# Conditioning units spread over FFNs and projections, gate tiles of the index stage and the sample steps moved, last output tiles reordered

## The chip, the cores and the metric

One core of a Trainium2 chip runs the whole program. The metric is the device time of one execution in microseconds; the median of several runs is compared. All data is 32-bit float, all weights lie in HBM and each is read once per execution.

## What is computed

Two layers of a transformer-like block, run for 256 prompt tokens and 8 x 16 sample tokens together (384 columns), model width 1024. Cut to what matters here:

```python
for l in range(DEPTH):                                   # DEPTH = 2
    mod = (silu(c) @ w_ada[l] + b_ada[l])                # 9 vectors of 1024 for each of 9 conditions
    h = rmsnorm(x, norm_g[l, 0]) * (1 + mod[:, 1]) + mod[:, 0]
    x = x + 0.5 * mod[:, 2] * rmsnorm(swiglu(h, ffn_w_in[l, 0], ffn_w_out[l, 0]), norm_g[l, 1])
    h = rmsnorm(x, norm_g[l, 2]) * (1 + mod[:, 4]) + mod[:, 3]
    h, state = token_mixing(h, ...)    # one projection w_in, three attentions, three gates, w_branch, w_out
    x = x + mod[:, 5] * rmsnorm(h, norm_g[l, 3])
    h = rmsnorm(x, norm_g[l, 4]) * (1 + mod[:, 7]) + mod[:, 6]
    x = x + 0.5 * mod[:, 8] * rmsnorm(swiglu(h, ffn_w_in[l, 1], ffn_w_out[l, 1]), norm_g[l, 5])
```

The condition c has nine rows (one prompt, eight samples), so `mod` is small, but w_ada is 1024 x 9216 per layer: 37.7 MB, read from HBM like any other weight.

## The kernel before, in words

Each engine has its own program, written out by hand, and the engines meet only in semaphores. TensorE's order is the order of its code. SyncE (SP) issues nearly all loads, in the order of its code too: where it waits for a semaphore, every later load waits with it.

**Conditioning units.** w_ada is cut into 18 units of 512 columns per layer, 36 in all, numbered `a`. A unit is `ada_unit` (line 605): 32 matmuls with the nine conditions as the stationary side, on a weight block of 128 x 8 x 512 (2.10 MB, two DMAs of 1024 KB, source line 337). Its sums are copied to `AR`, TensorE turns them with one transpose (`ada_turned`), and with the bias added they land in `MOD[l]`; `coefficients` then folds the norm gains in and raises `coef_ready`, for which the norms wait. Units 0 to 3 run at the start. Before, units 4 to 17 lie in layer 0's first FFN and 18 to 35 in its second: behind the FFN's pairs in `ADA_IN`, and behind the blocks of its output stage. There is one buffer for a unit's weights, `ADA`; its load is issued when the unit before has been summed (`acc_ready`).

**FFN.** `swiglu_in` makes 22 pairs of 128 hidden channels (gate and up). Three are plain, the other 19 use a Strassen-like scheme with seven products (line 683). Weights come through `RING`, two slots of 16 KB per partition, one block for two pairs. `swiglu_out` makes 6 of the 8 output tiles by the same scheme (line 730), then the last two plainly, for the first half of the columns at line 786 and the second half at line 795. Each of the last two tiles sums over two weight blocks, `half` 0 and 1; the second can be asked for only when the last product of line 730 has freed its slot.

**Projections.** `project(n)` (line 841) makes 30 tiles: block `i` of w_in (1.57 MB) is used by the three tiles 3i to 3i+2, from i = 2 on. SP asks for block i when `p_ready` says that block i-2 is used up:

```python
else:
    sp.wait_ge(p_ready, l * 30 + 3 * (i - 1))
```

ScalarE copies each tile out of PSUM. Then come q and k turned (`L907`), the indexer, the prompt's attention and 24 sample steps.

**Gate tiles.** The 24 tiles of the merge gates (`gate_tile`, line 895; 8 matmuls of 384 columns) depend on little and are strewn over the stages behind: 3 to 5 and 6, 7 (`GATE_INDEX`, `GATE_SCORE`) in the indexer, 8 to 16 in the prompt's attention, 17 to 23 in the sample steps of `GATE_STEP`. In a sample step TensorE turns the keys of step s+2 (line 1017), makes a gate tile if there is one, multiplies the values of step s-1 (line 1047) and makes the scores of step s+1 (line 1057); VectorE runs the softmax or the scan and, in the steps of `ROUND_S`, two or one rounds of choosing the top keys.

Of the kernel before, what the change touches and what calls it, by code (L numbers as in the profile page):

```python
# [42 lines left out]
NC = 9  # L43
# [21 lines left out]
GATE_STEP = dict(zip((0, 1, 2, 3, 5, 12, 19), range(17, 24)))  # L65
# [12 lines left out]
ADA_IN = [3, 5, 6, 8, 9, 11, 12, 14, 15, 17, 18, 20]  # L78
ADA_LAST = [17, 35]
# [25 lines left out]
def program(nc, t):  # L105
    with ExitStack() as ctx:
# [65 lines left out]
        ADA = qr(8192, KD * 512).rearrange("p (k w) -> p k w", w=512)  # L172
        ADA_FIRST = [RING[:, 0:4096], RING[:, 4096:8192], qr(8192, 4096), big(4096, 4096)]
# [149 lines left out]
        def _(sp):  # L323
# [53 lines left out]
            def next_ada(l, f, n):  # L377

                a = ADA_LAST[f] + 1 - (N_ADA, N_ADA - N_ADA_FIRST)[f == 0] + n
                if l == 0 and a <= ADA_LAST[f]:  # L380
                    sp.wait_ge(acc_ready, a)
                    ada_weights(ADA, a, ada_full)

            def swiglu_weights(l, f):


                gu = l * 44 + f * 22
                n_ada = 0
                if l == 0 and f:
                    sp.wait_ge(y_ready[1], 16)  # L390
                next_ada(l, f, 0)
                for n in range(PAIRS):
                    if n % 2 == 1:
                        i = (n - 1) // 2
                        sp.wait_ge(gu_ready, gu + n + 1)
                        if 1 <= i <= 8:
                            load_in(l, f, i + 2)
                        elif i > 8:
                            load_out(l, f, 0, i - 9)
                    if n in ADA_IN:  # L400
                        n_ada += 1
                        next_ada(l, f, n_ada)
                for blk in range(6):
                    mp, half = divmod(blk, 2)
                    if half == 0:
                        sp.wait_ge(half_used, l * 8 + f * 4 + mp + 1)
                    else:
                        sp.wait_ge(y_ready[1], (3 * l + 2 * f) * KD + 2 * mp + 2)
                    load_out(l, f, mp + 1, half)
                    n_ada += 1  # L410
                    next_ada(l, f, n_ada)
# [34 lines left out]
            for l in range(DEPTH):  # L446
# [5 lines left out]
                for i in range(N_PROJ):  # L452
# [44 lines left out]

                for g in range(1, 4):
                    gates(g)
# [70 lines left out]
        def _(pe):  # L570
# [48 lines left out]
            def ada_in_turn(a, bank=6, col=0):  # L619
                pe.wait_ge(ada_full, 32 * (a - N_ADA_FIRST + 1))  # L620
                ada_unit(ADA, bank, col)

            def swiglu_in(l, f):
# [3 lines left out]
                a = (N_ADA_FIRST, N_ADA)[f]  # L627
# [41 lines left out]
                for p in range(PLAIN, PAIRS):  # L669
# [32 lines left out]
                    if l == 0 and p in ADA_IN:  # L702
# [3 lines left out]
                        a += 1  # L706

            def swiglu_out(l, f):
                b = 3 * l + 2 * f
                a = (N_ADA_FIRST, N_ADA)[f] + len(ADA_IN)  # L710
                pending = None
# [3 lines left out]
                for mp in range(SEVEN_OUT):  # L715
                    n = fn * SEVEN_OUT + mp
                    for half in range(2):
# [29 lines left out]
                        if pending is not None:  # L747
                            ada_turned(pending)
                            pending = None
# [21 lines left out]
                        if l == 0 and a <= ADA_LAST[f]:  # L771
                            pe.wait_ge(mod_free, a + 1)
                            ada_in_turn(a, 7, P)
                            pending = a
                            a += 1
# [3 lines left out]
                for m in range(2):  # L779
                    pe.wait_ge(po_taken, taken - 1 + m)  # L780
                    for half in range(2):
                        if m == 0:
                            full(l, rs[half])
                        w = ring(l, rs[half], k2, 256)
# [3 lines left out]
                    mm.then_inc(y_ready[0], 1)  # L788
                    if m == 0 and pending is not None:
                        ada_turned(pending)  # L790
# [18 lines left out]
                if l == 0:  # L809
                    pe.wait_ge(mod_free, ADA_LAST[f] + 2)  # L810
# [16 lines left out]
            for l in range(DEPTH):  # L827
# [37 lines left out]
                for n in GATE_FIRST:  # L865
# [5 lines left out]
                    mm.then_inc(gate_ready, 1)  # L871
                for n in range(2, 30):
                    project(n)
                    if n == 20:
# [9 lines left out]
                pe.wait_ge(p_free, l * 30 + 30 + 3)  # L884

# [258 lines left out]
        def _(act):  # L1144
# [26 lines left out]
            def modulate_prompt(e, g, ks):  # L1171

                l, i = divmod(e, 3)
                act.wait_ge(coef_ready, (1, 2, 3, 4, 4, 4)[e])
# [49 lines left out]
            def take_ffn(l, f):  # L1224
# [3 lines left out]
                act.wait_ge(coef_ready, (2, 3, 3, 4, 4, 4)[b])  # L1228
# [35 lines left out]
            for l in range(DEPTH):  # L1264
# [15 lines left out]

                def take_gate(n, bank):
# [17 lines left out]
                for n in GATE_FIRST:  # L1299
                    take_gate(n, (4, 5, 3)[n])  # L1300
                for n in range(2, 30):
                    projected(n)
                    if n == 11:
# [78 lines left out]
                for n in range(6):  # L1382
# [87 lines left out]
                act.wait_ge(coef_ready, (2, 3, 3, 4, 4, 4)[b])  # L1470
# [57 lines left out]
        def _(dve):  # L1528
# [81 lines left out]
            def ada_rows(a, col=None):  # L1610
                dve.wait_ge(acc_ready, a + 1)
                V.tensor_copy(AR[:, :], PS[:, 6, 0:P] if col is None else PS[:, 7, col:col + P]).then_inc(ar_ready, 1)
# [23 lines left out]
            def swiglu_in(l, f):  # L1636

                gu = l * 44 + f * 22
                a = (N_ADA_FIRST, N_ADA)[f]
# [33 lines left out]
                for p in range(PAIRS):  # L1673
# [31 lines left out]
                    if l == 0 and p in ADA_IN:  # L1705
# [7 lines left out]
                if l == 0 and f == 0:  # L1713
                    coefficients(0, ((0, 1), (1, 0)), a - 1)
# [37 lines left out]
            def swiglu_out(l, f):  # L1752

                b = 3 * l + 2 * f
                a = (N_ADA_FIRST, N_ADA)[f] + len(ADA_IN)
                pending = None
# [5 lines left out]
                for q in range(2 * SEVEN_OUT):  # L1762
                    mp, half = divmod(q, 2)
                    if pending is not None:
                        ada_rows(pending, P)
                    if q + 1 < 2 * SEVEN_OUT:
                        out_weight_sums(l, f, q + 1)
                    if pending is not None:
                        ada_columns(pending)
                        pending = None  # L1770
                    if l == 0 and a <= ADA_LAST[f]:
                        pending = a
                        a += 1
# [25 lines left out]
                if pending is not None:  # L1799
                    ada_rows(pending, P)  # L1800
                    ada_columns(pending)
                if l == 0:
                    coefficients(f, (((1, 1), (2, 0), (2, 1)), [(i, z) for i in range(3) for z in range(2)])[f], ADA_LAST[f])
# [60 lines left out]
            for l in range(DEPTH):  # L1864
# [30 lines left out]
                reverse_scan(RSTD[0:NH, 0:NPROMPT - 1], VAR[0:NH, 1:NPROMPT], ZERO[0:NH, 1:NPROMPT], 0).then_inc(g_ready, 1)  # L1895

# [250 lines left out]
```

## Time and profile before

| what | value |
|---|---|
| median of 3 runs | 2592.48 us (2592.31 to 2592.51) |
| the profiled execution | 2593.86 us, its span 2592.0 us |
| TensorE matmul busy | 2457.0 us, 95% |
| TensorE weight load busy | 2049.7 us, 79% |
| VectorE busy | 1187.8 us, 46% |
| ScalarE busy | 565.3 us, 22% |
| granted TensorE clock, mean | 0.974 |
| HBM read | 377.66 MB, 149 GB/s over the span |

The span is the time from the first to the last recorded instruction; the profiled execution's own time is 1.9 us longer. A busy share of 95% does not say how fast the engine works: matmuls at the lower clock count as busy too. Layer 0 fills 0 to about 1359 us, layer 1 the rest; the first FFN of layer 0 runs from 42 to 397 us, its projections from 401 to 575 us, indexer and prompt attention to 717 us, sample steps to 889 us, its second FFN from 985 to 1352 us. Layer 1 repeats this without conditioning units.

### The profile page before, as it was taken

How to read it: one execution, taken by the hardware profiler on the slowest of the kernel's cores; microseconds unless marked ns; L12 is line 12 of the kernel's file. 1: busy time of each engine (PE TensorE's matmuls, PEld its weight loads, DVE VectorE, ACT ScalarE, POOL GpSimd, SP SyncE). 2: the span in 40 equal slices, each digit the busy share in tenths (PEclk: the TensorE clock that was granted, in tenths of full speed). 3: DMA queues.
4: the chain of work that ended last, by engine and by line, in shares of the span. 5: the costliest groups of instructions: out<-in, count | busy, mean ns of one | idle time of the engine just before them, and what ended most of it. 6: DMA issues, size and time to landing. Idle time of an engine off the chain costs nothing.

```text
span 2592.0 us, 40797 instructions
## 1 busy us (share of the span) xinstructions
PE 2457.0 (95%) x16820; PEld 2049.7 (79%) x16820; DVE 1187.8 (46%) x2626; ACT 565.3 (22%) x1250; POOL 62.9 (2%) x100
## 2 busy tenths in 40 slices
PE   7999999999998899999999999999999899999998
PEld 6999997655656579999989999865556565899997
DVE  3455522203667435556326664221056764256642
ACT  3000013113544312000122001220235332310011
POOL 0000000000012100000000000000000120000000
PEclk8999999999999899999999999999999998999999
DMA  8465532541269534556651333324323693413332
GB/s 302 163 228 209 174 114 70 148 146 62 87 212 290 189 116 142 208 209 215 214 195 63 107 122 105 123 71 140 106 86 135 208 305 126 161 66 110 111 110 70
DMA packets 299561, 389.91 MB, mean 150 GB/s; under 512 B 33678, under 2 KB 245386, under 8 KB 299379
## 3 DMA queue, kind: packets, MB, share of 16 engines
q1 hardware_dynamic: 281538, 339.52, 39.2%
q0 software_dynamic: 10752, 38.93, 4.8%
q10 hardware_dynamic: 7088, 8.87, 0.9%
q8 instruction: 134, 2.20, 0.4%
q14 instruction: 49, 0.39, 0.0%
HBM read 377.66 MB, written 9.62 MB: 149 GB/s over the span
## 4 chain that ended last, share of the span: by engine, by line
PE 85%; DMA 6%; DVE 4%; ACT 2%; SPq 1%; issue 1%; ACTq 0%; DVEq 0%
PE PS L683 24%; PE PS L730 12%; PE PS L841 12%; PE PS L895 9%; PE PS L1088 4%; DMA QR<-w_ada 3%; PE PS L610 3%; PE PS L666 3%; PE PS L650 2%; PE PS L795 2%; PE PS L786 2%; PE PS L1110 2%; PE PS L1102 2%; PE PS L1047 2%; PE PS L1017 1%; PE PS L1057 1%
## 5 line engine op out<-in xcount | busy, mean ns | idle before, releaser
L841 PE MATMUL PS<-RING,H 128*128 128x384 f32 (+1 forms) x960 | 307.2, 482 | 0.0
L841 PEld LDWEIGHTS PS<-RING,H 128*128 128x128 f32 x960 | 181.8, 190 | 121.0 <-issue 0.6
L895 PE MATMUL PS<-H,RING 128*128 128x384 f32 x672 | 231.5, 500 | 8.4 <-ACT QR L1389 8.4
L683 PE MATMUL PS<-OT,RING 128*128 128x192 f32 x1216 | 222.5, 326 | 0.0
L683 PE MATMUL PS<-H,RING 128*128 128x192 f32 x1216 | 215.5, 331 | 0.0
L683 PE MATMUL PS<-OT,QR 128*128 128x192 f32 x1216 | 210.0, 326 | 0.0
L683 PEld LDWEIGHTS PS<-H,RING 128*128 128x128 f32 x1216 | 200.6, 192 | 5.9 <-issue 5.7
L895 PEld LDWEIGHTS PS<-H,RING 128*128 128x128 f32 x672 | 128.2, 195 | 95.5 <-issue 9.8
L683 PEld LDWEIGHTS PS<-OT,RING 128*128 128x128 f32 x1216 | 201.8, 190 | 0.0
L683 PEld LDWEIGHTS PS<-OT,QR 128*128 128x128 f32 x1216 | 199.7, 190 | 0.0
L1216 ACT ACTIVATE QR<-QR 128x384 f32<-128x384 f32 x76 | 39.7, 523 | 509.2 <-DVE QR L1697 509.2
L683 PE MATMUL PS<-H,QR 128*128 128x192 f32 x608 | 111.2, 326 | 0.0
L683 PEld LDWEIGHTS PS<-H,QR 128*128 128x128 f32 x608 | 100.9, 190 | 0.0
L1088 PE MATMUL PS<-OT,RING 128*128 128x384 f32 x288 | 97.8, 504 | 1.0 <-DVE OT L2006 1.0
L1047 PE MATMUL PS<-QR 128*32 128x128 f32 (+1 forms) x1440 | 75.9, 297 | 21.7 <-DVE QR L2012 21.4
L1697 DVE TENSOR_TENSOR QR<-PS,QR 128x384 f32<-128x384 f32 x76 | 42.4, 558 | 116.7 <-PE PS L683 116.7
L730 PE MATMUL PS<-BIG,RING 128*128 128x192 f32 x528 | 90.5, 327 | 0.0
L1088 PEld LDWEIGHTS PS<-OT,RING 128*128 128x128 f32 x288 | 56.7, 198 | 41.3 <-issue 4.0
L1047 PEld LDWEIGHTS PS<-QR 128*32 128x32 f32 (+1 forms) x1440 | 51.4, 116 | 47.6 <-issue 43.8
L730 PEld LDWEIGHTS PS<-BIG,RING 128*128 128x128 f32 x528 | 86.0, 190 | 1.4 <-issue 1.4
L610 PE MATMUL PS<-QR,CT 128*32 128x128 f32 x2112 | 69.8, 288 | 18.2 <-DMA QR<-w_ada 18.1
L1017 PE MATMUL PS<-IDENT,QKT 128*128 128x128 f32 x576 | 76.9, 287 | 6.0 <-ACT QR L1440 4.0
(269 smaller groups left out, 3597.6 us busy)
## 6 DMA issues: line engine op xcount, KB each, us to landing
RING<-ffn_w_in SPq DMA_DIRECT2D x80, 1024.0 KB, 7.2
QR<-w_ada SPq DMA_DIRECT2D x66, 1024.0 KB, 9.0
RING<-w_in SPq DMA_DIRECT2D x64, 768.0 KB, 6.0
RING<-ffn_w_out SPq DMA_DIRECT2D x32, 768.0 KB, 4.7
RING<-ffn_w_out SPq DMA_DIRECT2D x32, 640.0 KB, 5.6
QKT<-cache_sb_k SPq DMA_DIRECT2D x16, 768.0 KB, 5.8
QR<-cache_sb_v POOLq DMA_DIRECT2D x16, 768.0 KB, 5.0
QKT<-cache_fox_k SPq DMA_DIRECT2D x16, 768.0 KB, 6.0
```

Of the source, the lines that this page charges most:

```text
L610: mm = pe.matmul(PS[32 * j:32 * j + 32, bank, col:col + P], CT[:, k, :], w[:, k, j * P:(j + 1) * P], start=(k == 0), stop=(k == KD - 1))
L650: pe.matmul(PS[:, 2 * p + part, 0:HALF], w[:, k, part * 256 + jj * P:part * 256 + (jj + 1) * P], H[:, k, GROUP[0]], start=(k == 0), stop=( ...
L666: mm = pe.matmul(PS[:, 2 * p + part, GROUP[1]], w[:, k, part * 256 + jj * P:part * 256 + (jj + 1) * P], H[:, k, GROUP[1]], start=(k == 0), ...
L683: mm = pe.matmul(PS[:, bank, GROUP[g]], a[:, k, :], x[:, k, :], start=(k == 0), stop=(k == 3))
L730: mm = pe.matmul(PS[:, bank, 0:HALF], a[:, k, :], x[:, k, :], start=(half == 0 and k == 0), stop=(half == 1 and k == kn - 1))
L786: mm = pe.matmul(PS[:, m, 0:HALF], w[:, k, m * P:(m + 1) * P], HID[:, half * k2 + k, GROUP[0]], start=(half == 0 and k == 0), stop=(half = ...
L795: mm = pe.matmul(PS[:, m + 2, 0:HALF], w[:, k, m * P:(m + 1) * P], HID[:, half * k2 + k, GROUP[1]], start=(half == 0 and k == 0), stop=(ha ...
L841: mm = pe.matmul(PS[:, n % 3, 0:width], H[:, k, tt * P:(tt + 1) * P], w[:, k, :], start=(k == 0), stop=(k == KD - 1))
L895: mm = pe.matmul(PS[:, bank, 0:T], w[:, k, (n % 3) * P:(n % 3 + 1) * P], H[:, k, :], start=(k == 0), stop=(k == KD - 1))
L1017: mm = pe.transpose(PS[:, a, c * P:(c + 1) * P], KC[:, s % 3, c, a * P:(a + 1) * P], IDENT[:, :])
L1047: mm = pe.matmul(PS[32 * a:32 * a + 32, 7, 0:P], PTS[0:n, c, a * 32:(a + 1) * 32], VC[0:n, s % 2, c, a * P:(a + 1) * P], start=(c == 0), s ...
L1088: mm = pe.matmul(PS[:, n, 0:T], w[:, 3 * n + k, m * P:(m + 1) * P], OT[:, 3 * n + k, :], start=(k == 0), stop=(k == NPAIR - 1))
```

## The change

It has four parts.

1. Conditioning units. `ADA_PAIR` says behind which pairs they stand: six in the first FFN of layer 0, four in its second, six in the first FFN of layer 1, none in output stages. The other sixteen stand in the projections, eight in each layer, behind the tiles of `ADA_TILE`, with a buffer of their own, `ADAP`, in `BIG`. There the copy to `AR` and the bias add are ScalarE's. `coefficients` is called at other places, six times in all.
2. Index stage: gate tile 6 and tile 7 each start when ScalarE has taken the first prompt scores (`relu_ready` 1) and no longer wait for the relu of the head two before.
3. Sample steps: gate tiles 21, 22 and 23 move from steps 5, 12 and 19 to steps 4, 6 and 15.
4. Last output tiles, first half of the columns: the loop over the two weight blocks is now outside and that over the two tiles inside.

```diff
-GATE_STEP = dict(zip((0, 1, 2, 3, 5, 12, 19), range(17, 24)))
+GATE_STEP = dict(zip((0, 1, 2, 3, 4, 6, 15), range(17, 24)))
...
-ADA_IN = [3, 5, 6, 8, 9, 11, 12, 14, 15, 17, 18, 20]
-ADA_LAST = [17, 35]
+ADA_PAIR = {(0, 0): (4, 7, 10, 13, 16, 19), (0, 1): (5, 9, 13, 17), (1, 0): (4, 7, 10, 13, 16, 19), (1, 1): ()}
+ADA_BASE = {(0, 0): N_ADA_FIRST, (0, 1): N_ADA, (1, 0): N_ADA + N_ADA_FIRST, (1, 1): 2 * N_ADA}
+ADA_TILE = (6, 9, 12, 15, 18, 21, 24, 27)
+COEF_NORM, COEF_GAIN = (1, 2, 3, 4, 5, 6), (2, 3, 3, 5, 6, 6)
...
+        ADAP = big(5120, KD * 512).rearrange("p (k w) -> p k w", w=512)
...
+            def proj_ada(l, n):
+
+                a = l * N_ADA + N_ADA - len(ADA_TILE) + n
+                sp.wait_ge(acc_ready, a)
+                ada_weights(ADAP, a, ada_full)
...
+                    if i == 1:
+                        proj_ada(l, 0)
+                    elif i >= 4:
+                        proj_ada(l, i - 3)
...
+                proj_ada(l, 7)
                 for g in range(1, 4):
                     gates(g)
...
-                for m in range(2):
-                    pe.wait_ge(po_taken, taken - 1 + m)
-                    for half in range(2):
-                        if m == 0:
-                            full(l, rs[half])
-                        w = ring(l, rs[half], k2, 256)
+                for half in range(2):
+                    full(l, rs[half])
+                    w = ring(l, rs[half], k2, 256)
+                    for m in range(2):
+                        if half == 0:
+                            pe.wait_ge(po_taken, taken - 1 + m)
                         for k in range(k2):
...
+                a, pending = l * N_ADA + N_ADA - len(ADA_TILE), None
                 for n in range(2, 30):
                     project(n)
+                    if pending is not None:
+                        ada_turned(pending)
+                        pending = None
+                    if n in ADA_TILE:
+                        pe.wait_ge(mod_free, a + 1)
+                        pe.wait_ge(ada_full, 32 * (a - N_ADA_FIRST + 1))
+                        ada_unit(ADAP, 7, P)
+                        pending = a
+                        a += 1
...
                     if h >= 2:
+                        pe.wait_ge(relu_ready, l * 6 + 1)
+                        gate_tile(GATE_SCORE[h - 2], h - 2, 0)
                         pe.wait_ge(relu_ready, l * 6 + (h + 1))
-                        gate_tile(GATE_SCORE[h - 2], h - 2, 0)
...
+                def conditioned(a):
+
+                    m = a % N_ADA * 4
+                    act.wait_ge(mod_ready, a + 1)
+                    begin()
+                    for j in range(4):
+                        ins = A(MOD[l][:, m + j, :], PS[:, 7, 32 * j:32 * j + NC], ACT.Identity, bias=BG[l][:, m + j:m + j + 1])
+                        if j < 3:
+                            link(ins)
+                    ins.then_inc(mod_free, 1)
...
-                        if n in (3, 4):
-                            take_gate(GATE_SCORE[n - 3], n - 3)
+                        if n in (2, 4):
+                            take_gate(GATE_SCORE[n // 2 - 1], n // 2 - 1)
...
+                coefficients(l, ((1, 1), (2, 0), (2, 1)), (l + 1) * N_ADA - 1)
```

How this moves instructions is read off each engine's list. On SP, in layer 0's projections, the loads that stand between block 2 of w_in (the one of 324 and 6 columns) and block 6; in brackets what the first of them waits for. Before:

```order
L345 DMA RING<-w_in 128x8x324 [waits p_ready]
L345 DMA RING<-w_in 128x8x6
L345 DMA RING<-w_in 128x4x384 [waits p_ready]
L345 DMA RING<-w_in 128x4x384
L345 DMA RING<-w_in 128x4x384 [waits p_ready]
L345 DMA RING<-w_in 128x4x384
L473 DMA QR<-cache_fox_logf 128x8x6 x4
L476 DMA OT<-cache_dsa_kidx 128x8x64 x4
```

and after the change:

```order
L348 DMA RING<-w_in 128x8x324 [waits p_ready]
L348 DMA RING<-w_in 128x8x6
L348 DMA RING<-w_in 128x4x384 [waits p_ready]
L348 DMA RING<-w_in 128x4x384
L348 DMA RING<-w_in 128x4x384 [waits p_ready]
L348 DMA RING<-w_in 128x4x384
L340 DMA BIG<-w_ada 128x4x512 [waits acc_ready]
L340 DMA BIG<-w_ada 128x4x512
L483 DMA QR<-cache_fox_logf 128x8x6 x4
L486 DMA OT<-cache_dsa_kidx 128x8x64 x4
```

Behind block 4 now stands the load of the layer's second projection unit; the pattern "block, then unit" repeats for blocks 5 to 9. On TensorE, the same stretch, tiles 2 to 29 (8 matmuls each; L880 and L882 are small transposes behind tile 20). Before:

```order
L841 MATMUL PS<-RING,H 128x384 x32
L841 MATMUL PS<-RING,H 128x330 x24
L841 MATMUL PS<-RING,H 128x384 x96
L880 MATMUL PS<-IDENT,QR 48x128 x4
L882 MATMUL PS<-IDENT,LF 6x128 x2
L841 MATMUL PS<-RING,H 128x384 x72
```

and the first part of it after the change, up to the second unit and its turn (L621 is the unit, L628 the turn):

```order
L841 MATMUL PS<-RING,H 128x384 x32
L841 MATMUL PS<-RING,H 128x330 x8
L621 MATMUL PS<-BIG,CT 32x128 x32
L841 MATMUL PS<-RING,H 128x330 x8
L628 MATMUL PS<-IDENT,AR 128x128
L841 MATMUL PS<-RING,H 128x330 x8
L841 MATMUL PS<-RING,H 128x384 x8
L621 MATMUL PS<-BIG,CT 32x128 x32
L841 MATMUL PS<-RING,H 128x384 x8
L628 MATMUL PS<-IDENT,AR 128x128
```

The first unit stands behind tile 6, the second behind tile 9, so one tile lies between the end of tile 8, when block 4 is asked for, and the second unit. In the index stage TensorE's list changes in its waits. L965 (after: L977) are the indexer's scores of the samples, heads 0 and 1 in one row; L895 (L906) the gate tiles 6 and 7. Before:

```order
L965 MATMUL PS<-QR 32x264 x15
L895 MATMUL PS<-H,RING 128x384 [waits slot_full1,relu_ready]
L895 MATMUL PS<-H,RING 128x384 x7
L965 MATMUL PS<-QR 32x264 x8
L895 MATMUL PS<-H,RING 128x384 [waits relu_ready]
L895 MATMUL PS<-H,RING 128x384 x7
L965 MATMUL PS<-QR 32x264 x8
```

After the change:

```order
L977 MATMUL PS<-QR 32x264 x15
L906 MATMUL PS<-H,RING 128x384 [waits slot_full1,relu_ready]
L906 MATMUL PS<-H,RING 128x384 x7
L977 MATMUL PS<-QR 32x264 [waits relu_ready]
L977 MATMUL PS<-QR 32x264 x7
L906 MATMUL PS<-H,RING 128x384 [waits relu_ready]
L906 MATMUL PS<-H,RING 128x384 x7
```

The order of the tiles is the same; the wait for the relu of heads 0 and 1 now stands on the scores, behind the gate tile and not ahead of it.

## Rows read from the trace of the kernel before

**Rows 1.** The page, section 4: share of the chain that ended last, by engine.
```profile
PE 85%; DMA 6%; DVE 4%; ACT 2%; SPq 1%; issue 1%; ACTq 0%; DVEq 0%
```

**Rows 2.** The waits of TensorE: us in total, times, longest us.
```profile
PE PS L610 <- DMA QR<-w_ada: 18.1, 6, 3.4
...
PE PS L786 <- DMA RING<-ffn_w_out: 10.6, 4, 2.9
```

**Rows 3.** The chain in order of time, first FFN: start us, us, what.
```profile
104.43 1.93 PE PS L610 x64
...
118.72 1.95 PE PS L610 x64
120.67 9.30 PE PS L683 x56
...
184.50 2.51 PE PS L610 x64
187.01 10.37 PE PS L683 x56
```

**Rows 4.** SP's queue in the first FFN: start us, us, what it issued.
```profile
104.46 0.99 SPq L345 DMA_DIRECT2D RING<-ffn_w_in  x2
```

**Rows 5.** The chain: first pair and output stage's start, three FFNs.
```profile
74.94 9.10 PE PS L683 x56
...
286.10 13.65 PE PS L730 x84
...
1018.71 9.10 PE PS L683 x56
...
1232.85 13.65 PE PS L730 x84
...
1392.60 172.90 PE PS L683 x1064
```

**Rows 6.** SP's queue in layer 0's projections: blocks 4 and 5 asked for.
```profile
465.94 0.92 SPq L345 DMA_DIRECT2D RING<-w_in  x2
...
481.42 0.92 SPq L345 DMA_DIRECT2D RING<-w_in  x2
```

**Rows 7.** Loads in four short windows: KB each, median us to landing.
```profile
RING<-ffn_w_in SPq DMA_DIRECT2D x2, 1024.0 KB, 6.4
...
QR<-w_ada SPq DMA_DIRECT2D x2, 1024.0 KB, 6.2
...
RING<-w_in SPq DMA_DIRECT2D x2, 768.0 KB, 5.4
...
RING<-w_in SPq DMA_DIRECT2D x2, 768.0 KB, 6.9
```

**Rows 8.** The chain at last output tiles, FFN 1 layer 0, FFN 2 layer 1.
```profile
371.94 10.99 PE PS L786 x66
...
2542.33 5.89 DMA RING<-ffn_w_out
2548.27 12.41 PE PS L786 x66
```

**Rows 9.** TensorE in the index stage, timeline: start, us, what, idle before.
```profile
608.18 1.99 PE L965 MATMUL PS<-QR 128*32 128x264 f32 x32
...
614.35 7.83 PE L895 MATMUL PS<-H,RING 128*128 128x384 f32 x16 [4.18 <-ACT QR L1389]
...
623.14 5.43 PE L895 MATMUL PS<-H,RING 128*128 128x384 f32 x16
```

**Rows 10.** TensorE's key turns in sample steps 4, 8, 12 and 13.
```profile
754.15 1.48 PE L1017 MATMUL PS<-IDENT,QKT 128*128 128x128 f32 x12
...
788.23 1.48 PE L1017 MATMUL PS<-IDENT,QKT 128*128 128x128 f32 x12
...
808.80 1.48 PE L1017 MATMUL PS<-IDENT,QKT 128*128 128x128 f32 x12
...
818.28 1.48 PE L1017 MATMUL PS<-IDENT,QKT 128*128 128x128 f32 x12
```

More of the change, by code:

```diff
@@ L377, in next_ada @@
             def next_ada(l, f, n):
-                a = ADA_LAST[f] + 1 - (N_ADA, N_ADA - N_ADA_FIRST)[f == 0] + n
-                if l == 0 and a <= ADA_LAST[f]:
+                a = ADA_BASE[l, f] + n
+                if n < len(ADA_PAIR[l, f]):
                     sp.wait_ge(acc_ready, a)
                     ada_weights(ADA, a, ada_full)
+            def proj_ada(l, n):
+                a = l * N_ADA + N_ADA - len(ADA_TILE) + n
+                sp.wait_ge(acc_ready, a)
+                ada_weights(ADAP, a, ada_full)
             def swiglu_weights(l, f):
@@ L388, in swiglu_weights @@
                 n_ada = 0
-                if l == 0 and f:
-                    sp.wait_ge(y_ready[1], 16)
+                if ADA_PAIR[l, f] and f:
+                    sp.wait_ge(y_ready[1], (3 * l + 2) * KD)
                 next_ada(l, f, 0)
@@ L399, in swiglu_weights @@
                             load_out(l, f, 0, i - 9)
-                    if n in ADA_IN:
+                    if n in ADA_PAIR[l, f]:
                         n_ada += 1
@@ L617, in ada_turned, with ada_in_turn @@
                 pe.transpose(PS[:, 7, 0:P], AR[:, :], IDENT[:, :]).then_inc(mod_ready, 1)
-            def ada_in_turn(a, bank=6, col=0):
+            def ada_in_turn(a):
                 pe.wait_ge(ada_full, 32 * (a - N_ADA_FIRST + 1))
-                ada_unit(ADA, bank, col)
+                ada_unit(ADA)
             def swiglu_in(l, f):
@@ L626, in swiglu_in @@
                 gu = l * 44 + f * 22
-                a = (N_ADA_FIRST, N_ADA)[f]
+                a = ADA_BASE[l, f]
                 pending = None
@@ L701, in swiglu_in @@
                         pending = None
-                    if l == 0 and p in ADA_IN:
+                    if p in ADA_PAIR[l, f]:
                         pe.wait_ge(u2_ready, n + 1)
@@ L787, in swiglu_out @@
                                            start=(half == 0 and k == 0), stop=(half == 1 and k == k2 - 1))
-                    mm.then_inc(y_ready[0], 1)
-                    if m == 0 and pending is not None:
-                        ada_turned(pending)
+                        if half == 1:
+                            mm.then_inc(y_ready[0], 1)
                 for half in range(2):
@@ L884, in _ @@
                 pe.wait_ge(p_free, l * 30 + 30 + 3)
+                pe.wait_ge(mod_free, a + 1)
                 def gate_tile(n, bank, taken):
@@ L1300, in _ @@
                     take_gate(n, (4, 5, 3)[n])
+                a, pending = l * N_ADA + N_ADA - len(ADA_TILE), None
                 for n in range(2, 30):
                     projected(n)
+                    if pending is not None:
+                        conditioned(pending)
+                        pending = None
+                    if n in ADA_TILE:
+                        act.wait_ge(acc_ready, a + 1)
+                        A(AR[:, :], PS[:, 7, P:2 * P], ACT.Copy).then_inc(ar_ready, 1)
+                        pending = a
+                        a += 1
                     if n == 11:
@@ L1638, in swiglu_in @@
                 gu = l * 44 + f * 22
-                a = (N_ADA_FIRST, N_ADA)[f]
+                a = ADA_BASE[l, f]
                 pending = None
@@ L1704, in swiglu_in @@
                         pending = None
-                    if l == 0 and p in ADA_IN:
+                    if p in ADA_PAIR[l, f]:
                         ada_rows(a)
@@ L1712, in swiglu_in @@
                         out_weight_sums(l, f, 0)
-                if l == 0 and f == 0:
-                    coefficients(0, ((0, 1), (1, 0)), a - 1)
+                if f == 0:
+                    coefficients(l, ((0, 1), (1, 0)), a - 1)
+                elif l + 1 < DEPTH:
+                    coefficients(l + 1, ((0, 0),), a - 1)
                 dve.wait_ge(gu_free, gu + 25)
@@ L1763, in swiglu_out @@
                     mp, half = divmod(q, 2)
-                    if pending is not None:
-                        ada_rows(pending, P)
                     if q + 1 < 2 * SEVEN_OUT:
                         out_weight_sums(l, f, q + 1)
[L1768 to L1773, printed above, removed]
                     if half == 0:
@@ L1798, in swiglu_out @@
                     scale_y(b, m)
[L1799 to L1803, printed above, removed]
             def boundary(b):
```

28 lines of the change are left out of this document (7 added, 21 removed).

## The prediction

> **What bounds the kernel now.** I read the page's head and chain first [rows 1]: of the span of 2592.0 us TensorE carries 85% of the chain that ends last, DMA 6%. So whatever makes TensorE wait, or makes it run slower, adds to the time nearly one for one, and only waits of TensorE are there to be won. The list of waits names two that this change touches [rows 2]: conditioning units waiting for w_ada, 18.1 us in six waits of at most 3.4 us, and the last output tiles waiting for their second weight block, 10.6 us in four. Then I read the chain in order of time inside the first FFN [rows 3]: a unit takes 1.93 us, and where two units stand one pair apart the second waits for its own load. Last I looked at the projections, where the change puts sixteen units: 28 tiles run there without a gap, a new weight block is asked for every 15.5 us, that is three tiles of 5.16 us [rows 6].
>
> **Units in the FFNs (less wait).** Before, 24 units lie between pairs of layer 0's two FFNs and 8 in its output stages; after, 16 lie between pairs (6, 4 and 6), 16 in the projections, none in the output stages. The count of units does not change, so their own 1.93 us and the turn after each cost the same in either place: zero net, with 2 us either way kept for it. What goes is what comes on top. The 19 sevens-pairs of a FFN without units take 172.90 us, those of FFN 1 of layer 0 take 286.10 - 74.94 = 211.2 us, those of FFN 2 1232.85 - 1018.71 = 214.1 us [rows 5]. Twelve units each are worth 12 x (1.93 + 0.2 + 0.1) = 26.8, where 0.2 is pair 9.30 against pair 9.10 [rows 3, 5] and 0.1 the turn, by the few hundredths over 9.10 between two pairs. Excess: 211.2 - 172.9 - 26.8 = 11.5 and 214.1 - 172.9 - 26.8 = 14.4, together 26 us: 18.1 us of waits and 8 us of TensorE running at half clock after some of them. After the change units are three or four pairs (28 us) apart and the longest load here, from the issue of the weight block ahead of it to the unit's start, took 118.72 - 104.46 = 14.3 us [rows 3, 4]. So no wait is left: **-26 us**.
>
> **Units in the projections (new wait).** Follow the SP queue. Block i of w_in is asked for when tile 3i-4 is done, and only behind it stands the load of unit i-3, whose matmuls come after tile 3i-3. So SP issues 1.57 MB of w_in and 2.10 MB of w_ada together, and TensorE wants the latter one tile, 5.16 us, later. This holds for units 1 to 6 of each layer (tiles 9, 12, ... 24). Unit 0 is loaded during the end of the FFN, unit 7 as soon as unit 6 is done with three tiles to go, 15.5 us: no wait for these two. How long is the load? The nearest row is the same shape in the FFN: 2.10 MB of ffn_w_in, then 2.10 MB of w_ada, 14.3 us from first issue to the unit. The w_in pair is smaller and lands after 5.4 us instead of 6.4 us [rows 7], so 13.2 us by that; by bytes 14.3 x 3.67 / 4.19 = 12.5. I take 13.0. Wait per unit 13.0 - 5.16 = 7.8 us. For unit 2 the dsa_v rows are stored at the same time and w_in lands at 6.9 instead of 5.4 [rows 7], +1.5; for unit 5 about 1 us of transposes after tile 20 helps, -1. Per layer 6 x 7.8 + 0.5 = 47.3, both layers **+95 us**. Bounds: no less than 12 x 6.5 = 78, no more than 12 x 9 = 108. Nothing covers it: TensorE's queue is in order, behind the unit stand the next tiles, and tiles there are on the chain. ScalarE takes over the copy and the four small bias adds of each unit; it is busy for 22% of the span and has one copy of half a microsecond to do per tile, so some 1.5 us more every third tile is hidden: 0. VectorE now waits for the last unit before it clears QIP; that clearing waits for stores which end after the last tile anyway: 0.
> The Trainium skill (DMA: Bandwidth & Descriptors, "Where 436 GB/s comes from") holds that HBM to SBUF loads are bound near 358 GB/s for one core, and its "Anatomy of one DMA" a fixed part of about 2 us. That estimate gives 12.2 us for the two loads, a wait of 7.1 and about 85 us in place of my 95.
>
> **The clock after these waits.** After the wait before 118.72, about 3 us, the unit took 1.95, unharmed; after the next, shorter one it took 2.51 and its pair 10.37 instead of 9.30, a loss of 1.65 [rows 3]; after 4.18 us a gate tile took 7.83 against 5.43, a loss of 2.4 [rows 9]. These are stretches at or partly at the lower of the two levels, 1.2 GHz for 2.4. A wait of 7.8 us is nearer the last; I take 2.2 each, 12 x 2.2 = **+26 us**, bounds 0 and 34. The Trainium skill (TensorE: Matmul & The Clock Gate, "Part 1: The HAM clock gate") says that an array left idle for long enough returns to 1.2 GHz and needs sustained work to come back; it speaks against the change, and by it the zero price is excluded, the low end being 12 x 1.65 = 20.
>
> **Last output tiles.** Before, half 0 of tile 6 (3.6 us) ran, then TensorE waited for the second block; after, half 0 of both tiles (7.2 us) runs first. The block lands 5.9 us after its issue is done, itself 0.4 us behind the last product [rows 8], so it is there at 6.3. The waits of 10.6 us go [rows 2], and so does the slow restart: 66 records took 12.41 us in two of the four places and 10.99 in the others [rows 8], against 10.8 for 66 at 3.6 per 22, 3.6 in all. **-14 us**. If block landing slips past 7.2, the difference comes back.
>
> **Score stage.** Gate tile 6 used to wait until ScalarE had taken the third scores, 4.18 us idle, then took 7.83 us at low clock; tile 7 followed after scores 2 [rows 9]. Now tile 6 starts at about 610.1, in that idle time and at full clock, and ends at 615.3, so scores 2 start at 615.3 and not at 622.1. Tile 7 and scores 3 follow; VectorE's two choices and one sum per head take 3 us, less than a tile. The prompt stage starts 6.8 us earlier, per layer 7, **-14 us**. Bounds 8 and 15: VectorE's chain is the next to be late.
>
> **Sample steps.** Steps without a tile take (808.80 - 788.23) / 4 = 5.1 us each, step 12 with one 818.28 - 808.80 = 9.5 [rows 10]. Steps 5 and 12 lose their tile; step 4 and step 6, where TensorE now waits for VectorE's choosing, take one. So steps 4 to 7, now 788.23 - 754.15 = 34.1 us for one tile, should take 9.5 + 5.1 + 9.5 + 5.1 = 29.2 for two. 4.9 + 4.4 there, and from 19 to 15 some 1.5; against it the K, V and bias loads of these steps, which now are asked for sooner. Per layer 8, **-16 us**, bounds 0 and 24 (both layers). Tile 21 needs its weights one step earlier, at about 755; SP asks for them right after step 3's turn, some 9 us before: just in time, and a microsecond late at worst.
>
> **Sum.** -26 + 95 + 26 - 14 - 14 - 16 = +51 us on a span of 2592.0: 2643. The profiled execution took 2593.86, 1.9 over its span, and the median of the runs is 2592.48, 1.4 below that: about **2643** for the median.
>
> **Rivals.**
> A, the likeliest (0.70): as above, with its own bounds 2618 to 2668.
> B (0.12): the clock does not fall in the twelve waits, as at 118.72 [rows 3]: 2643 - 26 = 2617, with the waits at their lower bound 2600. Only that one row speaks for it.
> C (0.08), the other side: the wait is no longer than in the FFN now, 3 us, because the unit's load does not trail the w_in block but shares the engines with it and the block lands late instead, where it has two tiles to spare. Then 12 x 3 = 36 in place of 95, and no slow restart: 2643 - 59 - 26 = 2558. The other terms sum to -70, so it decides below a wait of 5.8 us without the clock loss and of 3.6 with it. Against it: 2.10 MB with nothing ahead lands 6.2 us after its issue [rows 7], already 1.5 to 2 us too late, and sharing with 1.57 MB more can only lengthen that.
> D (0.10): the waits come as told, but gate moves and output tiles bring half of their 44 us or less, since the loads of the sample steps are late in their place: 2665, with none of it 2687.
> No change needs waits of 78, no clock loss and the gains at their upper ends (78 - 26 - 14 - 15 - 24 = -1): 0.05, out of B (0.03) and C (0.02). Faster is the rest of C, 0.06; slower 0.89. Within 0.2%, 5 us, is what a measurement here cannot tell from no change. Eight times in ten: 2610 to 2668, which leaves out C, the lowest of B and the upper end of D.
>
> **What would show it.** In the profile after: projection units on TensorE each preceded by an idle of 7 to 9 us ended by w_ada, six per layer, about 95 us in the list of waits; none before FFN units; granted clock below 1 in the projections; the stage from tile 2 to 29 about 143 + 17 + 47 + 13 = 220 us long; no wait of the last output tiles; gate tile 6 in 5.3 us, not 7.8. I am wrong if the w_ada loads land within 6 us of the block's issue, or if the sample steps give back more than 24 us per layer.

## The result, and the profile after

The changed kernel takes 2637.54 us (median of 4 runs, 2635.56 to 2639.47) against 2592.49 us for the kernel before; the ratio is 1.017, 95% interval 1.0153 to 1.0188. It is slower by 45 us. The forecast was 2643 us with a range of 2610 to 2668.

The list of TensorE's waits of the changed kernel (us in total, times, longest) begins thus:

```profile
PE PS L621 <- DMA BIG<-w_ada: 92.0, 12, 9.5
PE PS L1059 <- DVE QR L2033: 19.4, 22, 2.7
```

L621 is the unit (L610 before), BIG the projections' buffer. The two waits of [rows 2] are no longer in the list; one of twelve times and 92 us, more than five times the unit wait of before, has come. Where these twelve stand is seen in the timeline of TensorE in layer 0's projections (start us, us, what, idle before):

```profile
424.42 1.95 PE L621 MATMUL PS<-BIG,CT 128*32 128x128 f32 x64
...
448.94 3.43 PE L621 MATMUL PS<-BIG,CT 128*32 128x128 f32 x64 [8.19 <-DMA BIG<-w_ada]
452.30 5.43 PE L841 MATMUL PS<-RING,H 128*128 128x384 f32 x16
...
477.46 3.64 PE L621 MATMUL PS<-BIG,CT 128*32 128x128 f32 x64 [9.31 <-DMA BIG<-w_ada]
481.04 6.25 PE L841 MATMUL PS<-RING,H 128*128 128x384 f32 x16
...
560.33 3.64 PE L621 MATMUL PS<-BIG,CT 128*32 128x128 f32 x64 [6.84 <-DMA BIG<-w_ada]
...
607.11 1.96 PE L621 MATMUL PS<-BIG,CT 128*32 128x128 f32 x64
```

Unit 0 (424.42) and unit 7 (607.11) find their weights loaded and take 1.95 us. The others wait 6.8 to 9.3 us here (6.1 to 9.5 in layer 1), then take 3.4 to 3.6 us, and most of the next tiles are slow too (6.25 us at 481.04 against 5.43). That this is the clock, the windows view shows directly (stretch, its length, then busy us of PE, PEld, DVE, ACT, POOL with counts, granted clock, DMA share, GB/s):

```profile
477.50:481.00 3.50, 3.50 (x64) 3.15 (x64) 0.00 (x0) 0.00 (x0) 0.00 (x0) 0.50 0.02 5
```

The whole unit runs at a granted clock of 0.50, the lower of the two levels; in the work before the wait (460 to 463 us) it was 1.00. SP's queue of the same stretch, to be read beside [rows 6]:

```profile
463.03 0.92 SPq L348 DMA_DIRECT2D RING<-w_in  x2
463.99 1.37 SPq L340 DMA_DIRECT2D BIG<-w_ada  x2
...
492.59 0.92 SPq L348 DMA_DIRECT2D RING<-w_in  x2
493.55 1.32 SPq L340 DMA_DIRECT2D BIG<-w_ada  x2
```

The block asked for at 463.03 and the unit's load behind it lead to the unit's start at 477.46, 14.4 us later; a block is now asked for every 29.6 us here where it was every 15.5. What the stage costs as a whole the same view shows, one row for each layer:

```profile
399.40:632.10 232.70, 182.37 (x1030) 115.00 (x1029) 21.04 (x44) 34.96 (x96) 0.00 (x0) 0.90 0.48 151
1695.70:1928.80 233.10, 184.75 (x1029) 116.15 (x1028) 21.05 (x44) 35.13 (x96) 0.00 (x0) 0.88 0.47 151
```

The same stretch, from tile 2 to gate tile 3, of the kernel before, in the same view:

```profile
431.90:587.30 155.40, 152.07 (x510) 91.03 (x509) 20.36 (x41) 24.82 (x56) 0.00 (x0) 1.00 0.45 132
```

77 us more per layer, with the mean granted clock down from full to 0.9. The other changes are read from the chain (start us, us, what). In the first FFN, to be compared with [rows 5], and at its last output tiles, with [rows 8]:

```profile
74.96 18.20 PE PS L694 x112
...
261.02 75.08 PE PS L741 x462
336.10 14.30 PE PS L789 x88
```

The pairs, with six units in place of twelve, take 186.1 us instead of 211.2, with no wait; all 88 records of the last tiles run in one piece. In the index stage (timeline of TensorE, with [rows 9]):

```profile
652.96 1.99 PE L977 MATMUL PS<-QR 128*32 128x264 f32 x32
654.88 5.43 PE L906 MATMUL PS<-H,RING 128*128 128x384 f32 x16
660.24 1.10 PE L977 MATMUL PS<-QR 128*32 128x264 f32 x16
```

Gate tile 6 follows the scores at once and at full speed. And in the sample steps, the turns of steps 4, 5, 6 and 8, with [rows 10]:

```profile
792.27 1.47 PE L1029 MATMUL PS<-IDENT,QKT 128*128 128x128 f32 x12
...
801.76 1.48 PE L1029 MATMUL PS<-IDENT,QKT 128*128 128x128 f32 x12
806.62 1.47 PE L1029 MATMUL PS<-IDENT,QKT 128*128 128x128 f32 x12
...
820.98 1.48 PE L1029 MATMUL PS<-IDENT,QKT 128*128 128x128 f32 x12
```

Stage by stage, from the starts of these pieces in both chains (the spans are 2592.0 and 2635.9):

| stage | layer 0 | layer 1 |
|---|---|---|
| first FFN, pairs | -25.1 | +13.2 (six units came) |
| its output to tile 2 | -7.4 | -4.6 |
| projections, from tile 2 | +77.3 | +77.7 |
| index and prompt stages | -6.7 | -6.7 |
| sample steps | -12.1 | -9.2 |
| branches and output | +0.6 | -0.6 |
| second FFN, pairs | -32.5 | 0.0 |
| its output to the next stage | -15.6 | -4.5 |

The sum is +43.8 us, all but 0.1 us of the difference of the spans.

### The profile page after: what moved, and what is told of

The parts are those of the page before. It is cut to its first block, busy times and chain, and to the rows that moved or that the text cites. A ratio compares the mean times of both kernels' runs of the same rounds, so it can differ in the third digit from the quotient of the medians.

```text
span 2635.9 us, 40877 instructions
## 1 busy us (share of the span) xinstructions
PE 2452.4 (93%) x16820; PEld 2047.2 (78%) x16820; DVE 1179.1 (45%) x2594; ACT 585.3 (22%) x1330; POOL 62.9 (2%) x100
## 4 chain that ended last, share of the span: by engine, by line
PE 85%; DMA 8%; DVE 2%; ACT 2%; SPq 1%; issue 1%; ACTq 0%; POOL 0%; DVEq 0%; POOLq 0%
PE PS L694 26%; PE PS L741 11%; PE PS L841 9%; PE PS L906 8%; DMA BIG<-w_ada 5%; PE PS L1100 4%; PE PS L621 3%; PE PS L677 3%; PE PS L661 2%; PE PS L789 2%; PE PS L797 2%; PE PS L1122 2%; PE PS L1114 2%; PE PS L1059 1%; PE PS L1029 1%; PE PS L1069 1%
## 5 line engine op out<-in xcount | busy, mean ns | idle before, releaser
L841 PE MATMUL PS<-RING,H 128*128 128x384 f32 (+1 forms) x960 | 320.2, 491 | 0.0
L906 PE MATMUL PS<-H,RING 128*128 128x384 f32 x672 | 224.9, 489 | 0.0
L694 PEld LDWEIGHTS PS<-H,RING 128*128 128x128 f32 x1216 | 198.0, 190 | 3.5 <-issue 3.2
L906 PEld LDWEIGHTS PS<-H,RING 128*128 128x128 f32 x672 | 124.6, 190 | 83.7 <-issue 4.7
L621 PE MATMUL PS<-BIG,CT 128*32 128x128 f32 x1088 | 53.3, 377 | 92.0 <-DMA BIG<-w_ada 92.0
L621 PEld LDWEIGHTS PS<-BIG,CT 128*32 128x32 f32 x1088 | 47.0, 154 | 101.2 <-issue 101.0
```

Source lines behind the costliest of these rows:

```text
L621: mm = pe.matmul(PS[32 * j:32 * j + 32, bank, col:col + P], CT[:, k, :], w[:, k, j * P:(j + 1) * P], start=(k == 0), stop=(k == KD - 1))
L694: mm = pe.matmul(PS[:, bank, GROUP[g]], a[:, k, :], x[:, k, :], start=(k == 0), stop=(k == 3))
L841: mm = pe.matmul(PS[:, n % 3, 0:width], H[:, k, tt * P:(tt + 1) * P], w[:, k, :], start=(k == 0), stop=(k == KD - 1))
L906: mm = pe.matmul(PS[:, bank, 0:T], w[:, k, (n % 3) * P:(n % 3 + 1) * P], H[:, k, :], start=(k == 0), stop=(k == KD - 1))
```

## The experiments

The theory, as the prediction had it: the time is lost because SP asks for a unit's weights one tile before TensorE uses them, and every such wait is followed by a stretch at the lower clock; the other three parts give back 44 us. The rivals: the two streams of loads cannot both be served in the projections; the slow units have another cause than the clock; the smaller parts gave nothing, or their gains come from something else.

**Early load.** SP asks for units 1 to 6 before it waits for the w_in block's slot, that is as soon as the unit before is summed, with three tiles to go.

```diff
                     r = R_PROJ + i
+                    if i >= 4:
+                        proj_ada(l, i - 3)
                     if i == 0:
...
                     if i == 1:
                         proj_ada(l, 0)
-                    elif i >= 4:
-                        proj_ada(l, i - 3)
```

> The changed kernel, but SP issues the load of projection unit j (1 to 6) ahead of its wait for the w_in block, so as soon as unit j-1 is summed; nothing else differs. Theory: the twelve waits exist only because the load is asked for one tile before its use. With three tiles (15.5 us) ahead of it, none is left: 92 us of waits and about 28 us of slow restarts go, 2637.5 becomes about 2517, 0.97 of the kernel before. Rival (two streams of loads in the projections compete, so w_in comes late instead): w_in waits appear in the list and the time stays above 2560.

Measured: 2519.73 us (2518.18 to 2521.34), ratio to the kernel before 0.973 (0.9697 to 0.9763). The windows view of the projections of layer 0:

```profile
399.20:572.20 173.00, 169.67 (x1030) 104.43 (x1029) 21.06 (x44) 34.76 (x96) 0.00 (x0) 1.00 0.65 204
```

No unit waits any more, the granted clock is full again, and the stage takes 173.0 us: the 155.4 of before and 8 x 2.2 us for eight units. Nothing is left over, so the copy and the bias adds that ScalarE took over cost nothing either, as the prediction assumed. The DMA engines move 204 GB/s there, and the only wait for w_in that TensorE's list still has is one of 0.4 us at a gate tile, so the two streams can be served side by side. This moves 118 us by the place of six loads per layer in SP's queue.

The kernel before took 2593.91 us beside this kernel and the next three, and 2592.49 beside the changed kernel. Differences of medians between such groups of runs are therefore known to a few microseconds only, and the traces are the second witness. From tile 2 to the turn of q and k, both layers added, they show:

| kernel | us |
|---|---|
| before (no units there) | 287.5 |
| changed kernel | 442.4 |
| early load | 322.6 |
| unit's load first | 372.2 |
| one tile later | 367.0 |
| filler | 429.9 |

For the early load that is 119.8 us less than the changed kernel, beside the 118 of the medians.

**Unit's load first.** Both loads asked for at the same moment as in the changed kernel, w_ada ahead of w_in.

```diff
+                    if i >= 4:
+                        proj_ada(l, i - 3)
                     kind = PROJ[i]
```

> The changed kernel with the two loads swapped at the same moment: unit's w_ada first, w_in block behind it. If half of the wait is queueing behind the w_in block, the unit's load lands 7 to 8 us after tile 3i-4 and the wait falls from 7.7 to 2 to 3 us each, 12 x 5 = 60 us less, and 2637 becomes about 2570, with few of the slow restarts gone. If both loads share the engines evenly and order means little, the wait stays above 6 us and the time above 2615.

Measured: 2566.55 us (2563.07 to 2570.63), 71 us less than the changed kernel. The waits, and the loads of a short window in layer 0's projections (KB each, median us to landing):

```profile
PE PS L621 <- DMA BIG<-w_ada: 38.1, 12, 4.8
...
BIG<-w_ada SPq DMA_DIRECT2D x2, 1024.0 KB, 6.4
RING<-w_in SPq DMA_DIRECT2D x2, 768.0 KB, 9.5
```

Order matters: the unit's load now lands after 6.4 us and the block after 9.5. In the changed kernel it was the other way round. The same unit, in the window 434 to 448, has 10.5 us for its load and 5.8 for the block; for the next one, at 477.46, with the stores of dsa_v beside it, the view reads:

```profile
BIG<-w_ada SPq DMA_DIRECT2D x2, 1024.0 KB, 11.8
RING<-w_in SPq DMA_DIRECT2D x2, 768.0 KB, 6.9
```

So of the mean wait of 92.0 / 12 = 7.7 us, 4.5 were queueing behind the block; 38.1 / 12 = 3.2 remain because one tile (5.16 us) is shorter than a unit's load (6.4 us) even when nothing is ahead. The expectation had put the remaining wait at 2 to 3 us. The waits account for 54 of the 71 us; the rest is slow restarts that are gone: five of the twelve units now run in 1.95 us.

**One tile later.** The units stand one tile later, the loads are asked for as before.

```diff
-ADA_TILE = (6, 9, 12, 15, 18, 21, 24, 27)
+ADA_TILE = (7, 10, 13, 16, 19, 22, 25, 28)
```

> The changed kernel with each projection unit one tile later (tiles 7, 10, ... 28), loads issued as before. Theory: the load takes 12.8 us from the block's issue whatever TensorE does, so the wait shrinks by one tile, 5.2 us, to about 2.6 us: 12 x 5.2 = 62 us less, 2575; and since short waits here cost either nothing or 1.65 us in restarts, up to 15 us more, 2560 to 2575. Rival (TensorE's own reads slow the load, or the wait is of another cause): less than 40 us gained.

Measured: 2563.76 us (2560.25 to 2564.99), 74 us less. The waits in total, and in the chain two of the loads with the units behind them:

```profile
PE PS L621 <- DMA BIG<-w_ada: 33.8, 12, 4.3
...
457.42 13.08 DMA BIG<-w_ada
470.64 3.54 PE PS L621 x64
481.07 11.81 DMA BIG<-w_ada
493.02 1.95 PE PS L621 x64
```

The wait fell by (92.0 - 33.8) / 12 = 4.9 us each, one tile of 5.16 nearly; the loads are as long as they were (12.79 and 11.61 us for the same two in the changed kernel's chain). Five of the twelve shorter waits are followed by a slow unit (3.54 at 470.64), seven are not (1.95 at 493.02).

**Filler.** Ahead of each of the twelve waits TensorE repeats the eight matmuls of the last tile into a bank that is free there; nothing reads them.

```diff
                     if n in ADA_TILE:
+                        if n in ADA_TILE[1:7]:
+                            pe.wait_ge(gate_taken, l * 24 + 3)
+                            fw = ring(l, R_PROJ + PROJ_ORDER[n][0], KD, MIX)
+                            for k in range(KD):
+                                pe.matmul(PS[:, 3, 0:MIX], H[:, k, 0:P], fw[:, k, :], start=(k == 0), stop=(k == KD - 1))
```

> The changed kernel with eight matmuls of the last tile repeated into an unused bank ahead of each of the twelve waits (5.2 us of work whose result nobody reads). The load lands when it lands, so the filler costs nothing by itself and the wait recorded falls to 2.5 us. If the extra 2.3 us after each wait is the lower clock, it falls away in most places and the time drops by 15 to 28 us, to about 2615. If the slow unit has another cause (its weights' first read, the load still running), the time stays at 2637.

Measured: 2625.56 us (2624.46 to 2628.98), 12 us less than the changed kernel although TensorE does 62 us of work more; the stage is 12.5 us shorter in the traces. This is under the 15 us that I had put as the least, so the claim "in most places" was too strong: five of the twelve units run in 1.95 us, seven do not. The units in the timeline, layer 0:

```profile
447.17 3.52 PE L621 MATMUL PS<-BIG,CT 128*32 128x128 f32 x64 [2.52 <-DMA BIG<-w_ada]
475.84 3.64 PE L621 MATMUL PS<-BIG,CT 128*32 128x128 f32 x64 [4.19 <-DMA BIG<-w_ada]
504.37 3.04 PE L621 MATMUL PS<-BIG,CT 128*32 128x128 f32 x64 [3.09 <-DMA BIG<-w_ada]
531.40 2.78 PE L621 MATMUL PS<-BIG,CT 128*32 128x128 f32 x64 [2.50 <-DMA BIG<-w_ada]
558.17 1.96 PE L621 MATMUL PS<-BIG,CT 128*32 128x128 f32 x64 [1.58 <-DMA BIG<-w_ada]
583.03 1.95 PE L621 MATMUL PS<-BIG,CT 128*32 128x128 f32 x64 [1.96 <-DMA BIG<-w_ada]
```

Where the idle time is down to 2 us the unit is fast, with the same load just landed in the same buffer: the slowness belongs to the idle time ahead of the unit, not to its data. Where 2.5 us or more are left, it is still partly or wholly slow, though TensorE had worked up to that wait. The granted clock says the same: 0.50 over the unit at 475.84, 0.68 over the one at 531.40, 1.00 over the one at 558.17.

**Each small part undone.** Three kernels put back one part each: the gate tiles of the sample steps, the waits of the index stage, the loops of the last output tiles.

```diff
-GATE_STEP = dict(zip((0, 1, 2, 3, 4, 6, 15), range(17, 24)))
+GATE_STEP = dict(zip((0, 1, 2, 3, 5, 12, 19), range(17, 24)))
```

> The changed kernel with the gate tiles of the sample steps back at steps 5, 12 and 19. The stage took 21 us less in both layers together after the change, so this alone should bring 21 us back: about 2658. If part of the 21 us came from the earlier start of the stage (loads further ahead), less than 15 us come back.

```diff
                     if h >= 2:
-                        pe.wait_ge(relu_ready, l * 6 + 1)
+                        pe.wait_ge(relu_ready, l * 6 + (h + 1))
                         gate_tile(GATE_SCORE[h - 2], h - 2, 0)
-                        pe.wait_ge(relu_ready, l * 6 + (h + 1))
...
-                        if n in (2, 4):
-                            take_gate(GATE_SCORE[n // 2 - 1], n // 2 - 1)
+                        if n in (3, 4):
+                            take_gate(GATE_SCORE[n - 3], n - 3)
```

> The changed kernel with gate tiles 6 and 7 waiting for the relu two heads before again. Theory: 6.7 us per layer, 2651, with the 4.2 us idle and the 7.8 us tile back in the profile.

```diff
-                for half in range(2):
-                    full(l, rs[half])
-                    w = ring(l, rs[half], k2, 256)
-                    for m in range(2):
+                for m in range(2):
+                    pe.wait_ge(po_taken, taken - 1 + m)
+                    for half in range(2):
...
```

> The changed kernel with the last output tiles' loops in the old order. Theory: four waits of 2.5 to 3 us and their slow restarts come back, 14 us in all: 2652.

And one with all three put back:

> The units' new places alone, with the other three parts undone. If the parts add up (no part hides behind another), it takes 2637.5 + 21 + 13 + 14 = 2686; if they share a cover, it comes out under 2675.

Measured, against 2637.54 for the changed kernel:

| kernel | us | range | more than the changed kernel |
|---|---|---|---|
| steps undone | 2654.22 | 2651.8 to 2654.92 | 16.7 |
| index stage undone | 2650.51 | 2645.43 to 2652.84 | 13.0 |
| last tiles undone | 2658.50 | 2652.68 to 2665.20 | 21.0 |
| all three undone | 2684.94 | 2680.72 to 2694.53 | 47.4 |

The three alone add up to 50.7, together they are 47.4: within the spread of the runs they are independent. The kernel before took 2589.01 us beside these four, 3.5 us less than beside the changed kernel; taken by the ratios to it, the last column would read 20, 16, 24 and 54 us. So each of these values is known to about 4 us.

The traces are sharper. The sample steps, from the first key turn to the first matmul of the branches, take 355.8 us in both layers together before the change, 353.4 with the steps undone and 355.6 with all three undone. In the changed kernel they take 334.5, but in seven more traces of kernels whose sample steps are the same code they take 334.9 to 342.1, 337.9 on average with it. So the tiles' places are worth about 17 us, and the 21.3 of the stage table are 17 and a trace that happened to be the shortest of eight.

The last tiles are worth more than the 14 forecast. Their chain says why:

```profile
342.07 12.67 PE PS L789 x66
...
1317.71 12.67 PE PS L789 x66
...
1652.69 12.67 PE PS L789 x66
...
2619.60 12.40 PE PS L789 x66
```

Before the change two of these four restarts had been fast, 10.99 us [rows 8]; here all four are slow. With 11.3 us of waits that makes 11.3 + (12.67 + 12.67 + 12.67 + 12.40) - 4 x 10.8 = 18.5 us; the remaining 2 or 3 are within the spread of the runs. In the kernel with all three undone the last of the four, slow before the change, restarts fast (10.99 us) after a wait of 2.8 us.

**The place of the last gate tile, with early loads.** Three kernels on one chip in five rounds: the early load again, the same with tile 23 at step 19, the same with it at step 21.

```diff
-GATE_STEP = dict(zip((0, 1, 2, 3, 4, 6, 15), range(17, 24)))
+GATE_STEP = dict(zip((0, 1, 2, 3, 4, 6, 19), range(17, 24)))
```

In the third kernel the last place is 21.

> The kernel of the early loads once more, beside the next two on one chip: about 2520, to set the scale for differences of a few microseconds.

> Early loads, gate tile 23 back at sample step 19 and not 15. My estimate for this move was 1.5 us per layer, so 3 us slower than at step 15; if the move to step 15 hides the tile under the wait for a bias load, it is 6 us or more slower.

> Early loads, gate tile 23 at sample step 21, where TensorE waits up to 8 us for the last V load in the trace. If a tile is hidden where TensorE waits for a load, it costs nothing there and the time falls by 3 to 6 us below step 15; if those waits only move (the steps are bound by the loads' own rate), it is within 3 us.

Measured: 2519.99 us (2517.04 to 2525.37), 2520.66 us (2518.99 to 2527.55) and 2522.47 us (2518.67 to 2525.76); the ratios to the kernel before are 0.9739, 0.9742 and 0.9739, each with an interval of 0.002 either way. The three cannot be told apart. The gain of the sample steps therefore comes from tiles 21 and 22; at steps 15, 19 and 21 tile 23 costs the same within the 2 or 3 us that can be seen here. The wait of up to 8 us that the third expectation speaks of is not in the traces: in the early-load kernel TensorE waits at most 2.2 us for a load of V, and no gap in its last steps is longer.

## Why the prediction was right

**The new wait.** Forecast 95 us in twelve waits of 6.5 to 9 us; measured 92.0 in twelve, 6.1 to 9.5 us. The load from block issue to unit was set at 13.0 us from a FFN row: the twelve measure 11.8 to 14.7, 12.9 on average. It had 1.5 more for unit 2 with the stores beside it: 14.4 us at 463.03 and a wait of 9.31, the longest of the layer. And it had 1 less for unit 5: 6.84, the shortest. The steps of the argument, the place in SP's queue, the queueing behind the block and the length of one tile, were each changed alone (early load, unit's load first, one tile later) and each moved the time as the argument says.

The second estimate of the prediction, from the Trainium skill (DMA: Bandwidth & Descriptors, "Where 436 GB/s comes from" and "Anatomy of one DMA"), gave 12.2 us for the same load and 85 us of waits. The total is near, but the trace does not bear out the rate in it: in the kernel before, in the window 104 to 119 of the FFN row, the two loads and nothing else move 380 to 423 GB/s for some 7 us on end, not 358. The fixed 2 us are given there for loads that GpSimd issues, while these are SP's. So it is in part luck that this estimate came close; the measured row is what the forecast stood on.

**The clock.** Forecast 26 us. The stage grew by 77.3 and 77.7 us; less 8 x 2.2 for the units themselves and 47.0 and 45.0 of waits, 12.7 and 15.1 are left, 28 us together. Every one of the twelve units was slow in the changed kernel, so rival B, that the clock holds, is excluded for waits of this length. The prediction gave it one row, the wait before 118.72; of the six unit waits in the trace before (2.35 to 3.45 us) the other five were all followed by a slow unit, 2.46 to 3.62 us, and only one of these five stands among its rows. The early load returns the clock to full and wins 118 us, waits and restarts together (92 + 28 = 120).

**FFN units.** Forecast -26 from the excess over plain pairs and units; by the stage table -25.1 - 32.5 + 13.2 with 8 x 2.2 added for the units that left the pairs, -27. The first FFN's 186.06 us are 172.9 + 6 x 2.2, no excess at all; also in the second FFN (181.67 = 172.9 + 4 x 2.2) and in layer 1. Moving a unit between stages cost nothing, as assumed: 2.2 us in a FFN and 2.2 in the projections.

**Last output tiles.** The mechanism was right and the waits are gone, but the term was mis-sized by its frame. In the traces of the two kernels the stretch from the first of these matmuls to line 795 fell from 72.0 to 57.2 us in the four places together, 14.8 us, near the 14 forecast, because two restarts had been fast before. Put back into the changed kernel it costs 18.8 us in the trace and 21 by the medians. The forecast took the two fast restarts as given; they did not recur in their places, so that its 14 met the 14.8 is in part luck.

**Index stage.** Forecast 14, by the traces 13.4 (6.7 in each layer), by undoing it 13.0. The steps of the argument are in the profile: the 4.18 us idle are gone, and the tile takes 5.43 us and not 7.83.

**Sample steps.** Forecast 16, by undoing them 16.7, by the traces about 17. Steps 4 to 7 take 28.7 us where 29.2 were forecast, so that part held. The 1.5 us per layer for moving tile 23 from step 19 to 15 was wrong: 0.7 us in all and inside the noise. The prediction's parts, 4.9 + 4.4 + 1.5, make 10.8 a layer; it wrote 8, with the loads of these steps against them and no price for those. Without the 1.5 the parts are 9.3, against 8.5 measured: that they came out at 16 owes something to two errors that cancel.

Sum by the two traces: -27 + 92 + 28 - 15 - 13 - 21 = +44, the difference of the spans, against +51 forecast; the 7 us too many are 5 in the sample steps (4 of them the short trace), 3 in the waits and 1 each in the FFN units and the last tiles, less 2 in the clock and 1 in the index stage. Rival C had the unit's load share the engines with the block and the block land late. The block landed after 5.8 and 6.9 us and the unit's load after 10.5 and 11.8, so in the changed kernel it did not apply. A wait as short as in the FFN is what the kernel with the unit's load first shows: there 3.2 us remain, and the kernel is 1% faster than before (0.990, 0.987 to 0.994). Rival D, small parts without effect, is excluded by the four kernels that undo them.

## What to carry to other kernels

When work is moved into another stage, move its load as well, and place the load by the time it takes there (here 13 us for two streams together) and not next to the load that happens to be issued nearby. On an engine that carries the chain, a wait costs its own length and then the slow restart, here 7.7 + 2.3 us. A queue that issues in order is part of the schedule: six loads per layer a few lines higher turned 1.7% slower into 2.7% faster.

## What the runs showed of the hardware

A wait of a given length does not fix what the restart costs. After 6.1 to 9.5 us idle all twelve units of the changed kernel ran slow. The kernels with the unit's load first, with one tile later and with the filler have 36 shorter unit waits, the kernel before has six:

| idle us | unit slow | unit 1.95 us |
|---|---|---|
| 4.2 to 4.8 | 6 | 0 |
| 2.3 to 3.5 | 18 | 9 |
| 1.1 to 2.3 | 0 | 9 |

In the middle row nearly equal waits end differently: 2.50 us gave 2.78 (filler), 2.51 us gave 1.95 (one tile later), 3.33 us gave 1.95 (unit's load first), 2.35 us gave 2.51 [rows 3]. What decides there was not found. The same last output tiles restarted fast in two of four places before the change, in none of four with the last tiles undone and in one with all three undone, with waits of the same size (longest 2.9, 2.9 and 3.1 us). Keeping TensorE busy up to a wait of 2.5 us or more did not keep the restart fast: all seven such units of the filler kernel were slow.

Of two loads asked for within 1 us on SP's queue, the first landed first: the block after 5.8 us and the unit's 2.10 MB after 10.5, and with the order swapped the unit's after 6.4 and the block after 9.5.
